# Who scales the odd head's probabilities: VectorE takes one head of each pair from GpSimd in two attention stages

## The chip, the cores and the metric

The kernel runs on one core of a Trainium2 chip. TensorE multiplies matrices (and here also transposes), ScalarE does exponentials and copies, VectorE and GpSimd do elementwise work. GpSimd works in SBUF only. The metric is the device time of one execution in microseconds (us), as the median of several runs.

## The reference, cut to what matters

The reference is two transformer blocks in float32 over 512 tokens, model width 1024. Each block has one attention that the change touches.

- Block 1: sparse attention with 8 heads of 64. Since there are only 8 key blocks and 16 would be selected, "selected" and "window" attention are both plain causal attention with a linear position bias, on keys and values of their own. So there are 8 heads x 2 branches. For each, `softmax(q k^T - slope*distance)` is multiplied by a sigmoid gate of the query and by the values. A third, compressed branch has 31 keys.
- Block 2: causal attention with 8 heads of 64 and a bias by distance: `softmax(q k^T / 8 + bias) v`, beside a 31-tap convolution whose output is normalised and joined with it.

A softmax row is `exp(s - max) / sum`. The change is about who multiplies a row of exponentials by `1/sum` (in block 1 by gate/sum).

## The kernel before

The program is one list of instructions per engine, in an order written by hand; engines meet at counting semaphores. An engine works its list in order, so an instruction that waits holds back all behind it.

Work in an attention stage goes by pairs of heads. `PAIRS` (block 1) has 32 entries `(qt, h, x)`: query tile `qt` from 3 down to 0, then heads `h, h+1` and branch `x`. `PAIRS2` (block 2) has 16. A pair of query tile `qt` has `(qt+1)*128` key columns: 512, 384, 256 and 128. `PER_QT` is 8 pairs per tile in block 1, and 4 in block 2. The even head of a pair is b=0, the odd head is b=1. The steps of pair p are:

1. `scores(p)` on TensorE writes two PSUM banks.
2. `top(p)` on VectorE (line 1395; block 2: 2140) adds bias and mask and finds the negated row maximum, as one custom instruction and a short read of its accumulator per head.
3. `probabilities(p)` on ScalarE (L1353; L2030) takes the exponentials into SBUF (`PR`; for the first two pairs `SQ` and `TMP`) and their row sums `LS`.
4. `factors(p)` on VectorE (L1403 and L1404; block 2: L2147) makes `RL` = 1/sum for both heads, in block 1 times the gate.
5. `nsa_pool` and the end of `conv_pool` on GpSimd (L1484; L2225) multiply both heads' rows by `RL`, even head first, each signalling `p_scaled` (`p2_scaled`).
6. `turn(p)` on TensorE (L329) transposes the scaled rows block by block, even head and then odd head.
7. `save_probs` (L1342; block 2 `save_pairs`, L1992) copies the transposed rows to SBUF. In block 1 VectorE copies the even head and ScalarE the odd one, in a few iterations ScalarE both; in block 2 ScalarE copies both.
8. `values(p)` on TensorE (L1260; L1907) multiplies by the values.

The loops over iteration i run these shifted against one another. On TensorE: `scores(i)`, `turn(i-2)`, `values(i-3)` in block 1; `turn(i-2)`, `scores(i+1)`, `values(i-3)` in block 2. On VectorE in block 1: `factors(i-1)`, `top(i)`, copy of pair i-2; a few iterations add parts of the compressed branch's softmax (L1453 to L1472) and the low halves of a finished query tile. On VectorE in block 2: `top(i, 0)`, `factors(i-1)`, `top(i, 1)`, one convolution tap (L2086). On ScalarE: exponentials of pair i and then the copies of pair i-2. So `top(i)` in block 1 stands behind `factors(i-1)`, which waits for ScalarE's exponentials of pair i-1, which wait for `top(i-1)`.

Two iterations of block 1 also carry `compressed_values` (L1269) on TensorE between `values` and the next `scores`. In block 2 two iterations stage weights (L302 on ScalarE, L309 on VectorE), and the first `values` of a query tile waits until ScalarE and VectorE have read out the accumulator of the tile before (L2036, L2153). GpSimd works off 49 additions of the convolution (L2217) before its first scaling of block 2.

Of the kernel before, what the change touches and what calls it, by code (L numbers as in the profile page):

```python
# [24 lines left out]
ALU = mybir.AluOpType  # L25
# [3 lines left out]
P = 128  # L29
# [72 lines left out]
def build(nc, wstream, xT, pT, cols_d, ident_d, causal_d, consts_d, cneg_d, c01_d, near_d,  # L102
          wsm_d, w1k_d, w1v_d, w2_d, bias2_d, out):
    with ExitStack() as ctx:
# [3 lines left out]
        def sem(name):  # L108
            return ctx.enter_context(nc.semaphore(name))
# [973 lines left out]
        def gdn_pool(pool):  # L1083
# [28 lines left out]
        s_ps, s_max, p_ready, rl_ready, p_scaled, pt_ps, o2_ps, acc_ps = (sem(n) for n in (  # L1112
            "s_ps", "s_max", "p_ready", "rl_ready", "p_scaled", "pt_ps", "o2_ps", "acc_ps"))
        pt_sb = [sem(f"pt_sb{b}") for b in range(2)]
        yb_hi, yb_lo = (sem(n) for n in ("yb_hi", "yb_lo"))
        gate_ready, mix_sum, mix_hi, mix_lo = (sem(n) for n in (
            "gate_ready", "mix_sum", "mix_hi", "mix_lo"))
# [105 lines left out]
        def nsa_pe(pe):  # L1223
# [12 lines left out]
            def turn(p):  # L1236
                qt, h, x = PAIRS[p]
                for b in range(2):
                    pe.wait_ge(p_scaled, 2 * p + b + 1)
                    if p:  # L1240
                        pe.wait_ge(pt_sb[b], p)
                    else:
                        bank_read(pe, "nv", b)
                    for kt in range(qt + 1):
                        last = turned(ps[:, 4 + b, kt * P:(kt + 1) * P], probs(p, b)[:, kt * P:(kt + 1) * P], ident[:, :])
                    last.then_inc(pt_ps, 1)
# [139 lines left out]
        def nsa_dve(dve, own):  # L1386
            vec = nc.vector
# [10 lines left out]
            def factors(p):  # L1398
                qt, h, x = PAIRS[p]
                dve.wait_ge(p_ready, 2 * p + 2)  # L1400
                if p >= 4:
                    dve.wait_ge(p_scaled, 2 * (p - 4) + 2)
                own.link(vec.reciprocal(RL[:, p % 4, :], LS[:, p % 4, :]))  # L1403
                vec.tensor_tensor(RL[:, p % 4, :], RL[:, p % 4, :], SG[:, qt, 9 + 3 * h + x:13 + 3 * h + x:3],  # L1404
                                  ALU.mult).then_inc(rl_ready, 1)

            def save_lo(q):
                qt = T - 1 - q
# [69 lines left out]
        def nsa_pool(pool):  # L1478
            for p in range(len(PAIRS)):
                n = (PAIRS[p][0] + 1) * P  # L1480
                pool.wait_ge(rl_ready, p + 1)
                for b in range(2):
                    x = probs(p, b)[:, 0:n]
                    nc.gpsimd.tensor_scalar(x, x, RL[:, p % 4, b:b + 1], None, ALU.mult).then_inc(p_scaled, 1)  # L1484

        def mix_gate(pe, b, i):
            weights_ready(pe, "mix", i, b)
# [339 lines left out]
        def ple_dve(dve):  # L1827
# [14 lines left out]
            "rl2_ready", "p2_scaled", "pt2_ps", "o3_ps", "y2_hi", "y2_lo"))  # L1842
        pt2_sb = [sem(f"pt2_sb{b}") for b in range(2)]
        ug_ready, prod_ready = (sem(n) for n in ("ug_ready", "prod_ready"))
        taps_begun, tap_done, last_tap_done, mu_ps, centred, csq_ready = (sem(n) for n in (
            "taps_begun", "tap_done", "last_tap_done", "mu_ps", "centred", "csq_ready"))
        var_ps, var_ready, var_root, var_rec, var_rows, normed, cu_ready, cu_hi, cu_lo = (sem(n) for n in (
            "var_ps", "var_ready", "var_root", "var_rec", "var_rows", "normed", "cu_ready", "cu_hi", "cu_lo"))
        PAIRS2 = [(qt, h) for qt in reversed(range(T)) for h in range(0, NH, 2)]
        PER_QT2 = len(PAIRS2) // T  # L1850
        ITER2 = range(2, len(PAIRS2) + 3)
# [20 lines left out]
        def blk2_pe(pe):  # L1872
# [13 lines left out]
            def turn(p):  # L1886
                qt, h = PAIRS2[p]
                if p == 0:
                    pe.wait_ge(tap_done, WHOLE)
                for b in range(2):  # L1890
                    pe.wait_ge(p2_scaled, 2 * p + b + 1)
                    if p:
                        pe.wait_ge(pt2_sb[b], p)
                    for kt in range(qt + 1):
                        last = turned(ps[:, 4 + b, kt * P:(kt + 1) * P], PR2[:, p % 3, b, kt * P:(kt + 1) * P], ident[:, :])
                    last.then_inc(pt2_ps, 1)
# [14 lines left out]
                last.then_inc(o3_ps, 1)  # L1911

            def norm_rows():
                pe.wait_ge(var_rec, 1)
                for t in range(T):
                    last = nc.tensor.matmul(ps[:, 7, t * P:(t + 1) * P], VC[:, t:t + 1].to_broadcast([P, P]),
                                            ident[:, :], start=True, stop=True)
                last.then_inc(var_rows, 1)
# [23 lines left out]
            def norm_mean():  # L1942

                pe.wait_ge(tap_done, len(TAPS))
                pe.wait_ge(last_tap_done, len(LATE_TAPS))
                for c in range(CC):
                    last = nc.tensor.matmul(ps[:, 7, :], ones[:, :], CU[:, c, :], start=c == 0, stop=c == CC - 1)
                last.then_inc(mu_ps, 1)

            def norm_var():  # L1950

                pe.wait_ge(csq_ready, CC)
                for c in range(CC):
                    for t in range(T):
                        last = nc.tensor.matmul(ps[:, 7, t:t + 1], UG[:, c, t * P:(t + 1) * P], ones[:, 0:1],
                                                start=c == 0 and t == 0, stop=c == CC - 1 and t == T - 1)
                last.then_inc(var_ps, 1)

            turn(0)
            scores(2)  # L1960
# [112 lines left out]
        def blk2_dve(dve, own):  # L2073
# [69 lines left out]
            def factors(p):  # L2143
                dve.wait_ge(p2_ready, 2 * p + 2)
                if p >= 4:
                    dve.wait_ge(p2_scaled, 2 * (p - 4) + 2)
                vec.reciprocal(RL2[:, p % 4, :], LS2[:, p % 4, :]).then_inc(rl2_ready, 1)  # L2147

            def save_lo(q):
                qt = T - 1 - q  # L2150
# [25 lines left out]
                    stage_lo(dve, "v2", 0, (i - I_STAGE - 1) // 2, True)  # L2176
                taps(1)
            save_lo(T - 1)
            dve.wait_ge(mu_ps, 1)
            own.link(vec.tensor_scalar(TMP[:, 0, :], ps[:, 7, :], 1.0 / 512, None, ALU.mult))  # L2180
            for c in range(CC):
                vec.tensor_tensor(CU[:, c, :], CU[:, c, :], TMP[:, 0, :], ALU.subtract).then_inc(centred, 1)
            dve.wait_ge(var_ps, 1)
            vec.tensor_scalar(VC[:, :], ps[:, 7, 0:T], 1.0 / 512, 4 * LN_EPS, ALU.mult, ALU.add).then_inc(var_ready, 1)
            dve.wait_ge(var_root, 1)
            vec.reciprocal(VC[:, :], VC[:, :]).then_inc(var_rec, 1)
            dve.wait_ge(var_rows, 1)
            for c in range(CC):
                vec.tensor_tensor(CU[:, c, :], CU[:, c, :], ps[:, 7, :], ALU.mult).then_inc(normed, 1)
# [22 lines left out]
        def conv_pool(pool):  # L2212
            for k, (j, c) in enumerate(LATE_TAPS):
                pool.wait_ge(prod_ready, k + 1)
                if j:
                    pool.wait_ge(last_tap_done, k)
                    nc.gpsimd.tensor_tensor(CU[:, c, :], CU[:, c, :], PT2[:, k // 2 % 2, k % 2, :], ALU.add).then_inc(last_tap_done, 1)  # L2217
                else:
                    nc.gpsimd.memset(B2[:, c:c + 1], 0.0).then_inc(last_tap_done, 1)
            for p in range(len(PAIRS2)):  # L2220
                n = (PAIRS2[p][0] + 1) * P
                pool.wait_ge(rl2_ready, p + 1)
                for b in range(2):
                    x = PR2[:, p % 3, b, 0:n]
                    nc.gpsimd.tensor_scalar(x, x, RL2[:, p % 4, b:b + 1], None, ALU.mult).then_inc(p2_scaled, 1)  # L2225

        def down2_act(act):
            def chunk(m, par, last, bank):
# [351 lines left out]
```

## Time and profile before

| | |
|---|---|
| three timed runs | 1582.62, 1585.09, 1585.92 us (median 1585.09) |
| span of the profiled execution, first to last instruction | 1580.2 us |
| granted TensorE clock over the span, share of full | 0.981 |
| TensorE matmul / weight load busy | 96% / 78% |
| VectorE, ScalarE, GpSimd busy | 55%, 41%, 14% |
| attention of block 1 | about 284 to 361 us |
| attention of block 2 | about 1095 to 1150 us |

The span is that of one execution, taken under the profiler; its own device time is not recorded apart from its span. The timed runs hold, beside the span, what lies before the first and behind the last instruction: the median is 4.9 us over the span. Matmul ends in the trace are modelled, so two matmuls in a row overlap a little. In the timeline a VectorE instruction likewise starts up to 0.1 us before the recorded end of the one before, where nothing is waited for.

### The profile page before, as it was taken

Reading aid. Unit: us, or ns where it says so; the run is one execution under the profiler, and the core shown is the slowest. Engines: PE = TensorE matmul, PEld = TensorE weight load, DVE = VectorE, ACT = ScalarE, POOL = GpSimd, SP = SyncE. Lnnn points to the kernel's source line nnn. Section 1 sums busy time; section 2 is a strip of 40 time slices with the busy share of each in tenths; the row PEclk is TensorE's granted clock in tenths of the full one; section 3 lists DMA queues with packets and bytes.
Section 4 is the critical chain, followed back from the end, with each engine's and each line's share of the span. In section 5 each row is a group of like instructions: output and inputs, shape, how many; then the busy total and the mean of one; then the engine's idle time right before and its main releaser. Section 6 shows DMA issues by size and latency. Waiting matters only on the chain. (4 is left out here: it accounts for less than half of the span.)

```text
span 1580.2 us, 21770 instructions
## 1 busy us (share of the span) xinstructions
PE 1518.0 (96%) x8438; PEld 1239.6 (78%) x8438; DVE 863.9 (55%) x1296; ACT 641.0 (41%) x936; POOL 217.1 (14%) x195
## 2 busy tenths in 40 slices
PE   6999999999999899999999998999899999999998
PEld 5778988667888787888888876876578888888886
DVE  5755456773444577676733266797635544443232
ACT  5454422562333344344432155454744443442221
POOL 0005000780000000000000001388700000000000
PEclk9999999999999899999999998999889999999999
DMA  5210042001223213223232233121102232322221
GB/s 203 91 54 16 2 174 73 21 2 61 96 87 130 80 54 106 106 80 106 81 106 91 91 126 107 54 102 58 54 28 80 106 106 80 106 95 77 92 91 72
DMA packets 22534, 132.17 MB, mean 84 GB/s; under 512 B 2480, under 2 KB 2864, under 8 KB 12224
## 3 DMA queue, kind: packets, MB, share of 16 engines
q1 hardware_dynamic: 20672, 123.48, 22.8%
q0 software_dynamic: 928, 6.36, 1.1%
q10 hardware_dynamic: 864, 1.36, 0.2%
q8 instruction: 49, 0.80, 0.2%
q14 instruction: 21, 0.17, 0.0%
HBM read 129.09 MB, written 2.10 MB: 83 GB/s over the span
## 5 line engine op out<-in xcount | busy, mean ns | idle before, releaser
L322 PE MATMUL ps<-AH,whi 128*128 128x512 f32 x1280 | 506.2, 395 | 29.8 <-DVE wlo L2273 12.6
L324 PE MATMUL ps<-AH,wlo 128*128 128x512 f32 x1280 | 501.9, 392 | 0.0
L323 PE MATMUL ps<-AL,whi 128*128 128x512 f32 x1280 | 501.9, 392 | 0.0
L309 DVE TENSOR_TENSOR wlo<-raw,whi 128x2048 fp32r<-128x2048 f32 (+3 forms) x124 | 252.2, 2034 | 261.0 <-ACT whi L302 260.6
L322 PEld LDWEIGHTS ps<-AH,whi 128*128 128x128 f32 x1280 | 242.7, 190 | 85.9 <-issue 21.4
L324 PEld LDWEIGHTS ps<-AH,wlo 128*128 128x128 f32 x1280 | 242.5, 189 | 51.4
L323 PEld LDWEIGHTS ps<-AL,whi 128*128 128x128 f32 x1280 | 242.7, 190 | 49.8 <-issue 0.2
L302 ACT ACTIVATE whi<-raw 128x2048 fp32r<-128x2048 f32 (+3 forms) x124 | 210.4, 1696 | 175.2 <-PE ps L324 175.2
L322 PE MATMUL ps<-HH,whi 128*128 128x512 f32 x352 | 136.9, 389 | 0.0
L323 PE MATMUL ps<-HL,whi 128*128 128x512 f32 x352 | 136.9, 389 | 0.0
L324 PE MATMUL ps<-HH,wlo 128*128 128x512 f32 x352 | 136.9, 389 | 0.0
L2217 POOL TENSOR_TENSOR CU<-CU,PT 128x512 f32<-128x512 f32 x49 | 76.3, 1556 | 10.1 <-ACT PT L2007 3.9
L322 PEld LDWEIGHTS ps<-HH,whi 128*128 128x128 f32 x352 | 66.1, 188 | 13.8
L323 PEld LDWEIGHTS ps<-HL,whi 128*128 128x128 f32 x352 | 66.1, 188 | 13.8
L324 PEld LDWEIGHTS ps<-HH,wlo 128*128 128x128 f32 x352 | 66.1, 188 | 13.5
L1484 POOL TENSOR_SCALAR PR<-PR,RL 128x384 f32<-128x384 f32 (+3 forms) x60 | 63.5, 1076 | 16.6 <-DVE RL L1404 16.3
L2264 POOL TENSOR_TENSOR hT<-CG,RR 128x512 f32<-128x512 f32 x2 | 2.5, 1267 | 426.5 <-ACT RR L2259 426.5
L2335 POOL DMA_DIRECT2D XF<-pT x1 | 0.8, 772 | 431.5 <-PE ps L324 431.5
L329 PE MATMUL ps<-ident,PR 128*128 128x128 f32 x224 | 40.4, 298 | 11.4 <-ACT PT L1992 5.2
L329 PEld LDWEIGHTS ps<-ident,PR 128*128 128x128 f32 x224 | 24.8, 145 | 32.3 <-issue 14.9
L2086 DVE SCALAR_TENSOR_TENSOR ps<-UG,cols,ps 128x512 f32<-128x512 f32 x67 | 47.6, 748 | 0.5
L1353 ACT ACTIVATE PR<-ps,NM 128x384 f32<-128x384 f32 (+3 forms) x60 | 30.5, 513 | 27.3 <-DVE NM L1395 27.2
(383 smaller groups left out, 1923.5 us busy)
## 6 DMA issues: line engine op xcount, KB each, us to landing
raw<-wstream SPq DMA_DIRECT2D x78, 1024.0 KB, 4.8
raw<-wstream SPq DMA_DIRECT2D x32, 704.0 KB, 4.1
raw<-wstream SPq DMA_DIRECT2D x16, 768.0 KB, 4.4
hT<-xT SPq DMA_DIRECT2D x4, 512.0 KB, 8.1
raw<-wstream SPq DMA_DIRECT2D x4, 512.0 KB, 3.7
W1k<-w1k_d POOLq DMA_DIRECT2D x1, 2048.0 KB, 11.4
W1v<-w1v_d POOLq DMA_DIRECT2D x1, 2048.0 KB, 18.3
BT<-bias_d POOLq DMA_DIRECT2D x1, 1024.0 KB, 5.6
```

The source lines that it names most:

```text
L302: nc.scalar.activation(WH[b][:, 0:n], RAW[b][:, 0:n], ACT.Copy).then_inc(w_hi_done, 1)
L309: nc.vector.tensor_tensor(WL[b][:, 0:n], RAW[b][:, 0:n], WH[b][:, 0:n].bitcast(F32), ALU.subtract).then_inc(w_lo_done, 1)
L322: nc.tensor.matmul(out_, WH[b][:, w], xh[:, k, :], start=start and k == 0, stop=False)
L323: nc.tensor.matmul(out_, WH[b][:, w], xl[:, k, :], start=False, stop=False)
L324: last = nc.tensor.matmul(out_, WL[b][:, w], xh[:, k, :], start=False, stop=stop and k == n - 1)
L329: return nc.tensor.transpose(out_, x, eye)
L1353: nc.scalar.activation(probs(p, b)[:, 0:n], ps[:, u % 4, 0:n], ACT.Exp, bias=NM[:, u % 4, :], scale=-1.0, accum_out=LS[:, p % 4, b:b + 1]) ...
L1484: nc.gpsimd.tensor_scalar(x, x, RL[:, p % 4, b:b + 1], None, ALU.mult).then_inc(p_scaled, 1)
L2086: ins = vec.scalar_tensor_tensor(to, src, w, acc(c), ALU.mult, ALU.add)
L2217: nc.gpsimd.tensor_tensor(CU[:, c, :], CU[:, c, :], PT2[:, k // 2 % 2, k % 2, :], ALU.add).then_inc(last_tap_done, 1)
L2264: nc.gpsimd.tensor_tensor(hT[:, m, :], OUT_TMP[n], RR[:, :], ALU.mult).then_inc(out_pooled, 1)
L2335: pool.dma_start(PX, pT.rearrange("(c p) s -> p c s", p=P)).then_inc(p_landed, 16)
```

## The change

For the odd head the multiplication moves from GpSimd to VectorE. VectorE does it as a `tensor_scalar` in SBUF, in place, directly behind the instruction that makes `RL`, after a wait for that instruction's own semaphore. It signals a new semaphore `odd_scaled`, which both attentions count on (32 pairs and then 16). GpSimd keeps the even head. `turn` waits for `odd_scaled` before the odd head and for `p_scaled` (now one count per pair) before the even head. To have a semaphore to spare, two pairs of semaphores of block 2's convolution norm are merged: `mu_ps` and `var_ps` into `norm_ps`, and `var_rec` into `var_ready`; the waits count accordingly.

```
@@ turn, block 1 (block 2 likewise)
-                    pe.wait_ge(p_scaled, 2 * p + b + 1)
+                    pe.wait_ge(odd_scaled if b else p_scaled, p + 1)
@@ factors, block 1
                 dve.wait_ge(p_ready, 2 * p + 2)
                 if p >= 4:
-                    dve.wait_ge(p_scaled, 2 * (p - 4) + 2)
+                    dve.wait_ge(p_scaled, p - 3)
                 own.link(vec.reciprocal(RL[:, p % 4, :], LS[:, p % 4, :]))
                 vec.tensor_tensor(RL[:, p % 4, :], RL[:, p % 4, :], SG[...], ALU.mult).then_inc(rl_ready, 1)
+                dve.wait_ge(rl_ready, p + 1)
+                y = probs(p, 1)[:, 0:(qt + 1) * P]
+                vec.tensor_scalar(y, y, RL[:, p % 4, 1:2], None, ALU.mult).then_inc(odd_scaled, 1)
@@ nsa_pool (conv_pool likewise with PR2, RL2, p2_scaled)
                 pool.wait_ge(rl_ready, p + 1)
-                for b in range(2):
-                    x = probs(p, b)[:, 0:n]
-                    nc.gpsimd.tensor_scalar(x, x, RL[:, p % 4, b:b + 1], None, ALU.mult).then_inc(p_scaled, 1)
+                x = probs(p, 0)[:, 0:n]
+                nc.gpsimd.tensor_scalar(x, x, RL[:, p % 4, 0:1], None, ALU.mult).then_inc(p_scaled, 1)
@@ factors, block 2
                 vec.reciprocal(RL2[:, p % 4, :], LS2[:, p % 4, :]).then_inc(rl2_ready, 1)
+                dve.wait_ge(rl2_ready, p + 1)
+                y = PR2[:, p % 3, 1, 0:(PAIRS2[p][0] + 1) * P]
+                vec.tensor_scalar(y, y, RL2[:, p % 4, 1:2], None, ALU.mult).then_inc(odd_scaled, 1)
@@ norm of the convolution: merged semaphores
-                pe.wait_ge(var_rec, 1)
+                pe.wait_ge(var_ready, 2)
-            dve.wait_ge(mu_ps, 1)
+            dve.wait_ge(norm_ps, 1)
-            dve.wait_ge(var_ps, 1)
+            dve.wait_ge(norm_ps, 2)
```

## Rows read from the trace of the kernel before

**Rows 1.** Stretch, length, busy PE, PEld, DVE, ACT, POOL, clock, DMA: block 1's attention.

```profile
284.00:362.00 78.00, 73.49 (x639) 47.66 (x638) 55.58 (x219) 47.25 (x163) 63.47 (x60) 1.00 0.04 12
```

**Rows 2.** What TensorE waited for, attention of block 1: total, times, longest.

```profile
PE ps L329 <- POOL PR L1484: 2.6, 10, 0.5
```

**Rows 3.** What TensorE waited for, attention of block 2.

```profile
PE ps L329 <- ACT PT L1992: 5.2, 6, 2.1
...
PE ps L329 <- POOL PR L2225: 1.7, 3, 0.8
```

**Rows 4.** Timeline of VectorE, block 1: start, length, instruction, idle before it.

```profile
293.82 0.70 DVE L1395 CUSTOM_DVE_ANT_0 ps<-ps,NEAR 128x512 f32<-128x512 f32 x1 [1.12 <-PE ps L1233]
...
296.29 0.16 DVE L1404 TENSOR_TENSOR RL<-RL,SG 128x2 f32<-128x2 f32 x1
296.92 0.70 DVE L1395 CUSTOM_DVE_ANT_0 ps<-ps,NEAR 128x512 f32<-128x512 f32 x1 [0.47 <-PE ps L1233]
...
323.20 0.57 DVE L1395 CUSTOM_DVE_ANT_0 ps<-ps,NEAR 128x384 f32<-128x384 f32 x1 [0.17 <-PE ps L1233]
...
325.32 0.16 DVE L1404 TENSOR_TENSOR RL<-RL,SG 128x2 f32<-128x2 f32 x1
325.65 0.57 DVE L1395 CUSTOM_DVE_ANT_0 ps<-ps,NEAR 128x384 f32<-128x384 f32 x1 [0.17 <-PE ps L1233]
...
333.75 0.43 DVE L1395 CUSTOM_DVE_ANT_0 ps<-ps,NEAR 128x256 f32<-128x256 f32 x1 [1.59 <-PE ps L1233]
...
341.33 0.16 DVE L1404 TENSOR_TENSOR RL<-RL,SG 128x2 f32<-128x2 f32 x1
341.41 0.42 DVE L1395 CUSTOM_DVE_ANT_0 ps<-ps,NEAR 128x256 f32<-128x256 f32 x1
...
343.19 0.16 DVE L1404 TENSOR_TENSOR RL<-RL,SG 128x2 f32<-128x2 f32 x1
...
351.31 0.29 DVE L1395 CUSTOM_DVE_ANT_0 ps<-ps,NEAR 128x128 f32<-128x128 f32 x1
...
352.74 0.16 DVE L1404 TENSOR_TENSOR RL<-RL,SG 128x2 f32<-128x2 f32 x1
```

**Rows 5.** Groups by shape, VectorE: busy, mean ns of one.

```profile
L955 DVE TENSOR_SCALAR SG<-SG 128x128 f32<-128x128 f32 x1 | 0.2, 227 | 1.7 <-ACT SG L847 1.7
L1342 DVE COPY PT<-ps 128x128 f32<-128x128 f32 x8 | 2.3, 287 | 0.9 <-PE ps L329 0.9
L2180 DVE TENSOR_SCALAR TMP<-ps 128x512 f32<-128x512 f32 x1 | 0.7, 692 | 4.2 <-PE ps L1947 4.2
L2131 DVE TENSOR_SCALAR V<-ps,cols 128x512 f32<-128x512 f32 x4 | 2.8, 746 | 5.6 <-PE ps L1937 5.6
```

**Rows 6.** Groups by shape, GpSimd in block 2's attention.

```profile
L2225 POOL TENSOR_SCALAR PR<-PR,RL 128x512 f32<-128x512 f32 x8 | 12.4, 1568 | 2.7 <-DVE RL L2147 2.7
...
L2225 POOL TENSOR_SCALAR PR<-PR,RL 128x128 f32<-128x128 f32 x8 | 4.7, 606 | 3.8 <-DVE RL L2147 3.8
```

**Rows 7.** VectorE and GpSimd at once: timelines, and GpSimd's instruction of line 1484 at 288.8.

```profile
966.35 2.39 POOL L2209 TENSOR_TENSOR BT<-BT,MB 128x1024 f32<-128x1024 f32 x1
...
966.87 2.43 DVE L1832 SCALAR_TENSOR_TENSOR E<-GP,E 128x512 f32<-128x512 f32 x1 [0.74 <-ACT GP L1798]
...
1104.82 1.56 POOL L2225 TENSOR_SCALAR PR<-PR,RL 128x512 f32<-128x512 f32 x1 [2.67 <-DVE RL L2147]
...
1105.23 0.82 DVE L2089 SCALAR_TENSOR_TENSOR ps<-UG,cols,CU 128x512 f32<-128x512 f32 x1
...
288.34 1.22 DVE L1456 TENSOR_TENSOR SC<-SC,SX 128x1024 f32<-128x1024 f32 x1
...
L1484 POOL TENSOR_SCALAR PR<-PR,RL x1: 2189/2189/2189, 288.8 to 288.8; 128x512 f32<-128x512 f32 x1
```

**Rows 8.** Busy time and granted clock (PEclk) in block 2's attention, stretches of 4 us.

```profile
1130.00:1134.00 4.00, 1.27 (x8) 0.70 (x8) 1.50 (x5) 3.91 (x10) 3.31 (x4) 0.92 0.63 246
1134.00:1138.00 4.00, 3.54 (x22) 2.64 (x24) 4.00 (x11) 1.42 (x6) 0.23 (x1) 0.50 0.09 16
```

More of the change, by code:

```diff
@@ L1114, in build @@
         pt_sb = [sem(f"pt_sb{b}") for b in range(2)]
+        odd_scaled = sem("odd_scaled")
         yb_hi, yb_lo = (sem(n) for n in ("yb_hi", "yb_lo"))
@@ L1844, in build @@
         ug_ready, prod_ready = (sem(n) for n in ("ug_ready", "prod_ready"))
[L1845 to L1848, printed above, removed]
+        taps_begun, tap_done, last_tap_done, norm_ps, centred, csq_ready = (sem(n) for n in (
+            "taps_begun", "tap_done", "last_tap_done", "norm_ps", "centred", "csq_ready"))
+        var_ready, var_root, var_rows, normed, cu_ready, cu_hi, cu_lo = (sem(n) for n in (
+            "var_ready", "var_root", "var_rows", "normed", "cu_ready", "cu_hi", "cu_lo"))
         PAIRS2 = [(qt, h) for qt in reversed(range(T)) for h in range(0, NH, 2)]
@@ L1890, in turn @@
                 for b in range(2):
-                    pe.wait_ge(p2_scaled, 2 * p + b + 1)
+                    pe.wait_ge(odd_scaled, len(PAIRS) + p + 1) if b else pe.wait_ge(p2_scaled, p + 1)
                     if p:
@@ L1947, in norm_mean @@
                     last = nc.tensor.matmul(ps[:, 7, :], ones[:, :], CU[:, c, :], start=c == 0, stop=c == CC - 1)
-                last.then_inc(mu_ps, 1)
+                last.then_inc(norm_ps, 1)
             def norm_var():
@@ L1956, in norm_var @@
                                                 start=c == 0 and t == 0, stop=c == CC - 1 and t == T - 1)
-                last.then_inc(var_ps, 1)
+                last.then_inc(norm_ps, 1)
             turn(0)
@@ L2145, in factors @@
                 if p >= 4:
-                    dve.wait_ge(p2_scaled, 2 * (p - 4) + 2)
+                    dve.wait_ge(p2_scaled, p - 3)
                 vec.reciprocal(RL2[:, p % 4, :], LS2[:, p % 4, :]).then_inc(rl2_ready, 1)
+                dve.wait_ge(rl2_ready, p + 1)
+                y = PR2[:, p % 3, 1, 0:(PAIRS2[p][0] + 1) * P]
+                vec.tensor_scalar(y, y, RL2[:, p % 4, 1:2], None, ALU.mult).then_inc(odd_scaled, 1)
             def save_lo(q):
@@ L2182, in blk2_dve @@
                 vec.tensor_tensor(CU[:, c, :], CU[:, c, :], TMP[:, 0, :], ALU.subtract).then_inc(centred, 1)
-            dve.wait_ge(var_ps, 1)
+            dve.wait_ge(norm_ps, 2)
             vec.tensor_scalar(VC[:, :], ps[:, 7, 0:T], 1.0 / 512, 4 * LN_EPS, ALU.mult, ALU.add).then_inc(var_ready, 1)
             dve.wait_ge(var_root, 1)
-            vec.reciprocal(VC[:, :], VC[:, :]).then_inc(var_rec, 1)
+            vec.reciprocal(VC[:, :], VC[:, :]).then_inc(var_ready, 1)
             dve.wait_ge(var_rows, 1)
@@ L2222, in conv_pool @@
                 pool.wait_ge(rl2_ready, p + 1)
-                for b in range(2):
-                    x = PR2[:, p % 3, b, 0:n]
-                    nc.gpsimd.tensor_scalar(x, x, RL2[:, p % 4, b:b + 1], None, ALU.mult).then_inc(p2_scaled, 1)
+                x = PR2[:, p % 3, 0, 0:n]
+                nc.gpsimd.tensor_scalar(x, x, RL2[:, p % 4, 0:1], None, ALU.mult).then_inc(p2_scaled, 1)
         def down2_act(act):
```

## The prediction

> **What bounds the kernel now.** I read the busy time by stretch first. In block 1's attention TensorE is busy 73.5 of 78 us, GpSimd 63.5, VectorE 55.6 [rows 1]. GpSimd is fuller here than anywhere else, so the change looks aimed at a bottleneck. The second view is what TensorE waited for: GpSimd's scaling costs it 2.6 us in ten short waits in block 1 and 1.7 us in three in block 2 [rows 2, 3]. That is the most that relieving GpSimd gives back at once: 4.3 us, 0.3% of the span. In block 2 ScalarE's copies cost it more, 5.2 us [rows 3].
>
> The third view is the timeline of VectorE, and it decides. In block 1 VectorE goes round a chain: `top(i)`, exponentials of pair i on ScalarE, `factors(i)`, and behind that in VectorE's list `top(i+1)`. Where nothing else holds it, `top` starts 0.08 us behind the start of L1404 (341.33 to 341.41) [rows 4]. So the chain's own length is L1404's start minus `top`'s start, plus 0.08, to be set against the pitch that the kernel has:
>
> - 512 columns: 296.29 - 293.82 + 0.08 = 2.55, pitch 3.10 (296.92 - 293.82), set by TensorE, for which VectorE waits 0.47.
> - 384: 325.32 - 323.20 + 0.08 = 2.20, pitch 2.45, TensorE again (wait 0.17).
> - 256: 343.19 - 341.41 + 0.08 = 1.86. The `top` at 341.41 waits for nothing: the chain is the pitch.
> - 128: 352.74 - 351.31 + 0.08 = 1.51, again without a wait.
>
> All from [rows 4]. The reader is to see that VectorE is half empty and is still on the path, because in each round it waits for ScalarE between `top` and `factors`.
>
> **The price of one scaling on VectorE.** The nearest row is L955, a `tensor_scalar` from SBUF to SBUF, 128 columns, 0.227 us; a copy of 128 columns out of PSUM takes 0.287 [rows 5]. From 128 to 512 columns the PSUM-source instructions grow from 0.287 to 0.692, 1.05 ns a column. L955 is 0.06 shorter than 0.287, about half of 128 columns at that rate. I take it that SBUF to SBUF runs two columns a step. A multiplier read from a tile rather than a constant adds 0.054 (0.746 against 0.692) [rows 5]. That makes 0.28 us for 128 columns, 0.35 for 256, 0.41 for 384, 0.48 for 512. The other end is one column a step: 0.34 to 0.75, as L2131 [rows 5].
>
> How much later is `top`? Today it starts 0.08 behind L1404's start. Then the scaling starts about 0.04 behind L1404's end (0.16 long), and `top` 0.08 before the scaling's end, so 0.12 plus the length behind L1404's start. The extra is the length plus 0.04: 0.52, 0.45, 0.39, 0.32 us for 512, 384, 256, 128 columns. In exchange GpSimd's pair falls from 3.1 to 1.6 us at 512 columns and from 1.2 to 0.6 at 128 [rows 6].
>
> **Block 1, on the profile's own clock.**
>
> - 512 columns: chain 2.55 + 0.52 = 3.07, still under TensorE's 3.10. Around 296 to 305 VectorE also does the compressed softmax and carries the path; there one or two scalings (0.5 each) are about repaid by GpSimd's waits that go. I take +0.1.
> - 384: 2.20 + 0.45 = 2.65 against 2.45, +0.20 a round, and full 0.4 in the first and last: +1.4 until TensorE does `compressed_values`, during which VectorE had waited 1.59 (at 333.75) [rows 4]. That wait swallows VectorE's lag, not TensorE's own, since `turn` waits for copies that are late too. I take +0.6.
> - 256: 1.86 + 0.39 against 1.86: +0.39 in five rounds, +0.55 in the two at the edges, 2.5; the second break gives back the lag of `top` beyond that of `turn`, which no longer waits for GpSimd: 0.85. +1.65.
> - 128: +0.32 in five rounds, +1.6. The last pair's odd head comes early and GpSimd's even head (0.61, later by the 0.25 for which VectorE holds it off) ends before two of them did: -0.2.
>
> Sum: 0.1 + 0.6 + 1.65 + 1.6 - 0.2 = +3.8 us. TensorE goes into dense products behind it, so the delay is kept.
>
> **Block 2.** Here `factors(i-1)` stands between `top(i, 0)` and `top(i, 1)`, a whole iteration behind its exponentials, so the chain has slack. TensorE's 1.7 us of waits for GpSimd go [rows 3]. Given back: the first odd scaling holds GpSimd up behind the convolution (0.5), and around the staged weights `top(i, 1)` is on the path and two scalings of 256 columns delay it (0.8). -1.7 + 0.5 + 0.8 = -0.4. The merged semaphores cost nothing: the counts are reached in the same order.
>
> **Does VectorE get the port?** The two engines can shut each other out [rows 7]. VectorE's L1832 took 2.43 beside GpSimd's L2209 and ended 0.56 after it: held off until GpSimd was through. GpSimd's scaling at 288.8 took 2.19 instead of 1.56, by the remainder of L1456. But L2089, with two SBUF inputs, began 0.41 us into GpSimd's scaling at 1104.82 and took 0.82 all the same [rows 7]: a GpSimd scaling lets go of the read side early. In the new kernel both start behind the same `RL`. VectorE should be first by some 0.05 us, and GpSimd, with half its work, should be idle by then. So I charge GpSimd, which has room, and not VectorE. The Trainium skill ("SBUF — State Buffer", Who interferes with whom) says that a `tensor_scalar` in the mode that uses both ports and a GpSimd instruction exclude each other, and that whichever issues first keeps the shared pair for its whole length. L1832's row agrees with that and L2089's does not. By the rule the sum stands if VectorE is first and becomes the third rival if it is not.
>
> **The sum.** +3.8 - 0.4 = +3.4 us: the profiled span would go from 1580.2 to 1583.6. The median stands 4.9 us over the span, so 1585.1 + 3.4 = 1588.5 us.
>
> **Rivals.**
>
> 1. *The scaling is hidden and GpSimd's waits go.* VectorE was idle 22 of 78 us [rows 1]; if `top` were not on the path, 2.6 + 1.7 would be saved: 1581. Against it: `top` at 341.41 waits for nothing. It decides if a scaling costs VectorE less than 0.1 us net. Taking in part of it, 1581 to 1585.
> 2. *One column a step.* The extras become 0.79, 0.66, 0.52, 0.38: the 512 chain passes TensorE's pitch (3.34 against 3.10, some +1.0 over four rounds), the 384 rounds grow by 0.2 and the 256 and 128 rounds by 0.13 and 0.06. Block 1 is +6.5, the kernel +6: 1591.
> 3. *GpSimd gets the port first and VectorE is held off.* If only while GpSimd reads (0.4 us at 512, by L2089's row, a quarter of it at 128) it adds about 6: 1594. If to GpSimd's end, each round adds 0.6 to 1.6 more, some 28 rounds: +30, 1615.
> 4. *TensorE's clock.* It fell to half (0.50) around 1133, behind a stretch in which TensorE was busy 1.27 of 4 us and ScalarE 3.91 [rows 8]. If it stays up in block 2, about 20 us at half clock shrink, and I estimate -5: 1583.5. If the longer rounds of block 1 bring it down there as well, some 20 rounds bound by TensorE at half its speed add 8: 1597. For the second speaks that TensorE will be idle a third of each 128-column round.
>
> **How the numbers follow.** Chances: forecast 0.50; rival 1 0.13; rival 2 0.12; rival 3 0.11 (two thirds of it the short hold); rival 4, clock kept, 0.07, clock lost, 0.07. The forecast is likeliest, and its own range, from errors of half a microsecond in each of the four steps, is 1586 to 1591. For eight in ten I leave out the fully held case, the best of rival 1 and part of the lost clock: 1582.5 to 1596. A change under 0.2%, 3.2 us, is what a measurement of this kernel can hardly tell from none. The forecast lies on that edge, its errors lean upward (a delay meets more waits than I followed), so it gives 0.30 slower and 0.20 same. Rivals 2, 3 and the lost clock give 0.28 slower and 0.02 same; rival 1 0.08 faster and 0.05 same; the kept clock 0.03 faster and 0.04 same. Together: faster 0.11, same 0.31, slower 0.58.
>
> **What would show it.** In block 1 `top` at 128 columns should come every 1.83 us instead of 1.51, at 256 columns every 2.25, at 384 every 2.65, at 512 still 3.1. The new instruction should take 0.28 to 0.48 us; 0.34 to 0.75 is rival 2; lengths that end with GpSimd's instruction are rival 3. GpSimd's even heads should be longer by about the scaling's length, and waits of TensorE for GpSimd nearly gone. I am wrong in the main step if `top` keeps its pitch at 256 and 128 columns, and wrong by the clock if PEclk differs from 1.00 in block 1 or from 0.50 around 1134 to 1154 in block 2.

## The result, and the profile after

The changed kernel takes 1587.14 us (1586.09 to 1589.44), the kernel before, timed beside it, 1583.58 (1579.62 to 1585.92). The ratio is 1.0024, 95% interval [1.0015, 1.0033], so the change costs 3.6 us by the medians, 2.4 to 5.2 by the interval. The prediction was 1588.5 us. It was made on an earlier median of before, 1585.09; as a difference it said +3.4. The profiled execution of the changed kernel took 1586.27 us, with a span of 1584.5 us. That leaves 1.8 us outside the span, and so it is in every run timed here. The profiled execution of the kernel before, with its span of 1580.2 us, then took about 1582.0 us (an estimate). So of the 4.9 us by which the earlier median stood over that span, some 3.1 are a profiled execution that was faster than the median. This moves the forecast's absolute value and not its difference.

Busy time by stretch, the 78 us of block 1's attention (PE, PEld, DVE, ACT, POOL, clock, DMA), to be set against [rows 1]:

```profile
284.00:362.00 78.00, 72.31 (x614) 45.91 (x612) 63.27 (x247) 46.03 (x161) 37.13 (x30) 0.96 0.02 9
```

GpSimd lost 26 us of work in this stretch, VectorE took on 8. Two things have to be noticed beside that: TensorE got less done in the stretch (614 records against 639; a few records can be missing), and its clock is no longer 1.00.

What TensorE waited for in block 1's attention, and then in block 2's (total, times, longest), against [rows 2, 3]:

```profile
PE ps L329 <- ACT PT L1343: 3.7, 10, 1.5
PE ps L329 <- DVE PT L1343: 0.3, 2, 0.2
```

```profile
PE ps L329 <- ACT PT L1995: 6.5, 6, 2.6
PE ps L1910 <- DVE AL L2159: 3.1, 2, 2.2
PE ps L329 <- POOL PR L2230: 0.4, 1, 0.4
```

The kernel before has this line for ScalarE's copies in block 1:

```profile
PE ps L329 <- ACT PT L1342: 1.5, 2, 1.0
```

The waits for GpSimd went as intended, 2.6 us to none and 1.7 to 0.4. They didn't turn into time, since the waits for ScalarE's copies grew, from 1.5 to 3.7 us in block 1 and from 5.2 to 6.5 in block 2. In ScalarE's list these copies stand behind the exponentials, which wait for `top`.

The timeline of VectorE in block 1, against [rows 4]. L1409 is the new scaling, L1396 is `top`, L1405 makes `RL`:

```profile
321.40 0.56 DVE L1396 CUSTOM_DVE_ANT_0 ps<-ps,NEAR 128x384 f32<-128x384 f32 x1
...
323.52 0.16 DVE L1405 TENSOR_TENSOR RL<-RL,SG 128x2 f32<-128x2 f32 x1
323.71 0.42 DVE L1409 TENSOR_SCALAR PR<-PR,RL 128x384 f32<-128x384 f32 x1
324.05 0.56 DVE L1396 CUSTOM_DVE_ANT_0 ps<-ps,NEAR 128x384 f32<-128x384 f32 x1
...
340.86 0.42 DVE L1396 CUSTOM_DVE_ANT_0 ps<-ps,NEAR 128x256 f32<-128x256 f32 x1
...
343.09 0.42 DVE L1396 CUSTOM_DVE_ANT_0 ps<-ps,NEAR 128x256 f32<-128x256 f32 x1
...
356.78 0.29 DVE L1396 CUSTOM_DVE_ANT_0 ps<-ps,NEAR 128x128 f32<-128x128 f32 x1
...
358.20 0.16 DVE L1405 TENSOR_TENSOR RL<-RL,SG 128x2 f32<-128x2 f32 x1
358.40 0.29 DVE L1409 TENSOR_SCALAR PR<-PR,RL 128x128 f32<-128x128 f32 x1
358.60 0.29 DVE L1396 CUSTOM_DVE_ANT_0 ps<-ps,NEAR 128x128 f32<-128x128 f32 x1
```

`top` has no bracket behind it in these rounds: it waits for nothing but its place in VectorE's list. Its pitch is 2.65 us at 384 columns (324.05 - 321.40), 2.23 at 256 and 1.82 at 128, where it had been 2.45, 1.86 and 1.51. From the first `top` to the last it is 94.59 us (264.01 to 358.60), before 91.17 (266.18 to 357.35): +3.42.

The new instruction by shape, and GpSimd's even heads by shape (busy, mean ns), the latter against [rows 6]:

```profile
L1409 DVE TENSOR_SCALAR PR<-PR,RL 128x384 f32<-128x384 f32 x8 | 3.4, 420 | 0.3
L1409 DVE TENSOR_SCALAR PR<-PR,RL 128x512 f32<-128x512 f32 x6 | 2.9, 486 | 0.2
L1409 DVE TENSOR_SCALAR PR<-PR,RL 128x256 f32<-128x256 f32 x8 | 2.8, 353 | 0.3
L1409 DVE TENSOR_SCALAR PR<-PR,RL 128x128 f32<-128x128 f32 x8 | 2.3, 286 | 0.3
```

```profile
L1487 POOL TENSOR_SCALAR PR<-PR,RL 128x512 f32<-128x512 f32 x6 | 11.1, 1858 | 17.5 <-DVE RL L1405 17.5
...
L1487 POOL TENSOR_SCALAR PR<-PR,RL 128x128 f32<-128x128 f32 x8 | 5.6, 696 | 9.2 <-DVE RL L1405 9.2
```

The part that the forecast did not have is at the end of block 1. Busy time and granted clock in stretches of 4 us, columns as in [rows 1], first the kernel before, then the changed one:

```profile
352.00:356.00 4.00, 3.52 (x26) 2.02 (x26) 2.93 (x19) 3.09 (x16) 3.04 (x6) 1.00 0.00 0
356.00:360.00 4.00, 3.13 (x22) 1.59 (x21) 2.11 (x15) 2.20 (x11) 3.34 (x6) 1.00 0.01 2
360.00:364.00 4.00, 3.75 (x24) 3.04 (x24) 0.29 (x1) 0.27 (x1) 0.21 (x1) 1.00 0.03 6
364.00:368.00 4.00, 4.00 (x21) 2.96 (x20) 0.00 (x0) 0.04 (x1) 0.00 (x0) 1.00 0.00 0
```

```profile
352.00:356.00 4.00, 2.99 (x23) 1.69 (x21) 3.08 (x18) 2.75 (x15) 1.39 (x2) 1.00 0.00 2
356.00:360.00 4.00, 3.65 (x17) 1.75 (x16) 2.71 (x17) 2.23 (x13) 1.39 (x2) 0.50 0.00 0
360.00:364.00 4.00, 3.91 (x18) 2.73 (x19) 0.94 (x4) 0.53 (x2) 0.70 (x1) 0.50 0.03 6
364.00:368.00 4.00, 4.00 (x15) 3.27 (x15) 0.00 (x0) 0.00 (x0) 0.00 (x0) 0.72 0.00 0
```

TensorE's clock fell from 2.4 to 1.2 GHz (1.00 to 0.50) at 356 us, behind a stretch in which it was busy 2.99 of 4 us, and came back near 366. In the last of these stretches 15 of the dense products' matmuls are recorded instead of 21. The first tanh of those products (ScalarE, start and length), first before, then after:

```profile
369.91 0.63 ACT L1516 ACTIVATE SQ<-SQ 128x512 f32<-128x512 f32 x1 [1.36 <-DVE SQ L1526]
```

```profile
373.16 0.63 ACT L1519 ACTIVATE SQ<-SQ 128x512 f32<-128x512 f32 x1 [1.36 <-DVE SQ L1529]
```

It comes 12.56 us after the last `top` before (369.91 - 357.35) and 14.56 after (373.16 - 358.60): +2.00 us beyond the chain's +3.42.

This gives marks at which all profiles can be compared. The third stretch ends with the last `top` of block 2, the fourth with the span:

| stretch, us | before | after |
|---|---|---|
| start to block 1's first `top` | 266.18 | 264.01 |
| first to last `top` of block 1 | 91.17 | 94.59 |
| to the first tanh | 12.56 | 14.56 |
| to block 2's last `top` | 773.59 | 774.45 |
| to the end | 436.70 | 436.89 |
| span | 1580.20 | 1584.50 |

The first row varies from execution to execution though its code is the same in all kernels: it lies between 263.5 and 268.2 us in the profiles of this study. The fourth lies between 771.6 and 775.5, with short falls of the clock in some profiles. So two single spans can't be compared to a microsecond. The second and third rows can: the second is 94.59 to 94.65 us in all four profiles with block 1 as in the changed kernel (one of them with repeated transposes), and 91.17 and 91.21 in the two with block 1 as before.

### The profile page after: what moved, and what is told of

Its sections match the earlier page's. It is cut to its first block and busy times, and to the rows that moved or that the text cites. A ratio compares the mean times of both kernels' runs of the same rounds, so it can differ in the third digit from the quotient of the medians.

```text
span 1584.5 us, 21770 instructions
## 1 busy us (share of the span) xinstructions
PE 1521.1 (96%) x8438; PEld 1241.8 (78%) x8438; DVE 882.7 (56%) x1344; ACT 641.5 (40%) x936; POOL 174.2 (11%) x147
## 5 line engine op out<-in xcount | busy, mean ns | idle before, releaser
L2089 DVE SCALAR_TENSOR_TENSOR ps<-UG,cols,ps 128x512 f32<-128x512 f32 x67 | 47.6, 748 | 0.5
L1487 POOL TENSOR_SCALAR PR<-PR,RL 128x384 f32<-128x384 f32 (+3 forms) x30 | 37.1, 1238 | 48.6 <-DVE RL L1405 48.6
```

The lines of the kernel that those rows point to most:

```text
L1487: nc.gpsimd.tensor_scalar(x, x, RL[:, p % 4, 0:1], None, ALU.mult).then_inc(p_scaled, 1)
L2089: ins = vec.scalar_tensor_tensor(to, src, w, acc(c), ALU.mult, ALU.add)
```

## Experiments

All times are medians, each with its ratio to the kernel before run on the same chip. That kernel's median was 1583.56 us beside the two runs of one block alone, the price alone and the first run of the later place. It was 1584.03 beside the relief alone, the changed kernel again, its filled gaps and the later place in block 1 alone, and 1583.33 beside the other four. The ratio is not quite that of the two medians; the two can differ by 0.1%. "Block 1's attention" below means the second row of the table, "the way to the tanh" the third.

### One block alone

Block 1 changed and block 2 as before:

```
@@ block 2: turn, factors, conv_pool as in the kernel before
-                    pe.wait_ge(odd_scaled, len(PAIRS) + p + 1) if b else pe.wait_ge(p2_scaled, p + 1)
+                    pe.wait_ge(p2_scaled, 2 * p + b + 1)
```

> Only block 1's attention has the change, block 2's is as before. Chain theory: the whole loss is here, +3.8 us against the kernel before (+3 to +6, the upper part if TensorE's clock falls at the stage's end as it did in the profile after), and top comes every 2.65, 2.24 and 1.83 us at 384, 256 and 128 columns. Rival, noise of the clock elsewhere: the pitches are the same but the time is within 1 us of before.

Measured: 1587.9 us, ratio 1.0033 [1.0020, 1.0045]. Block 1's attention takes 94.65 us, the way to the tanh 14.60: both as in the changed kernel.

Block 2 changed and block 1 as before (the same edit in `turn`, `factors` and `nsa_pool` of block 1):

> Only block 2's attention has the change. Chain theory: no chain is lengthened, so -0.4 us (-1.5 to +0.5), and TensorE's wait for GpSimd goes from 1.7 to about 0.4 us. Rival, VectorE's added work costs wherever it stands: +1 to +2 us.

Measured: 1584.05 us, ratio 1.0000 [0.9991, 1.0009]. Block 1's attention 91.21 us, the way to the tanh 12.56: both as before. The whole loss is in block 1, and block 2 gives nothing that can be measured: the interval is 1.4 us to either side, so the forecast -0.4 is neither confirmed nor excluded.

### The price alone, and the relief alone

VectorE gets an instruction where the scaling stands, while GpSimd still scales both heads:

```
@@ factors, block 1 of the kernel before
                 vec.tensor_tensor(RL[:, p % 4, :], ..., ALU.mult).then_inc(rl_ready, 1)
+                dve.wait_ge(rl_ready, p + 1)
+                vec.memset(FIL[:, 0:(240, 320, 384, 384)[qt]], 0.0)
```

> The kernel before, in which GpSimd still scales both heads, and in block 1 VectorE writes zeros to an unused tile where the changed kernel has the scaling (240, 320, 384, 384 columns, some 0.26 to 0.39 us, nothing read from SBUF). Price without relief. Chain theory: pitches of 1.8, 2.2, 2.6 us at 128, 256, 384 columns, and no gain from GpSimd: +4 to +5 us, slightly more than block 1 alone. Rival, the loss comes from GpSimd being held off by VectorE's use of the port: about 0, since nothing holds GpSimd here.

Measured: 1590.33 us, ratio 1.0048 [1.0035, 1.0061], 6.8 us over before by the medians, more than the expected 4 to 5. Block 1's attention takes 98.30 us (+7.1), with pitches of 2.70, 2.28 and 1.86 to 1.88 us. The way to the tanh is 14.22: the clock falls at this stage's end too (0.50 from 364 to 372 us). The memsets took 258 ns for the 128-column pairs, 325 for 256 and 378 for the others:

```profile
L1407 DVE MEMSET filler<- 128x384 f32 x14 | 5.3, 378 | 2.0
L1407 DVE MEMSET filler<- 128x320 f32 x8 | 2.6, 325 | 1.1
L1407 DVE MEMSET filler<- 128x240 f32 x8 | 2.1, 258 | 0.9
```

An instruction that computes nothing for anyone, in that place in the list, is enough to lengthen the rounds.

The other half: GpSimd scales the even head, nobody the odd one, in both blocks. This kernel leaves that factor out of the odd head's output.

```
@@ turn, both blocks (here block 1)
-                    pe.wait_ge(p_scaled, 2 * p + b + 1)
+                    pe.wait_ge(rl_ready if b else p_scaled, p + 1)
```

> GpSimd scales the even head only, and nobody scales the odd one (its probabilities go on unscaled, so this output leaves that factor out); the odd head's transposes wait for the factors themselves. It shows what taking the work from GpSimd is worth before its price on VectorE. Chain theory: GpSimd ended almost no wait, so the distances stay those of the kernel before (3.1, 2.46, 1.86, 1.50 us) and the gain is small, 1.5 to 4 us: 1579.5 to 1582. If GpSimd had set the pace, the distances shrink and it gains 6 us or more, under 1577.5.

Measured: 1579.0 us, ratio 0.9960 [0.9945, 0.9976]: 5.0 us under before, 1 us more than expected. Block 1's attention takes 88.95 us, -2.2 against before; the pitches stay 1.86 and 1.50 us at 256 and 128 columns. So the relief is worth 2.2 us in block 1's attention and the price 7.1. Together they would be +4.9 and the changed kernel shows +3.4: the two don't add. The trace of the price-only kernel shows where. Half of the 3.7 us by which its attention is longer than the changed kernel's, 1.9 us, comes in one round at the change from 512 to 384 columns. There `top` waits 1.98 us for TensorE against 0.53 in the changed kernel, while GpSimd does six scalings of 512 columns without a pause (302.73 to 312.41 us). In most of the other rounds it is 0.05 us: the memset is shorter than the scaling, but it starts 0.13 us behind the end of `RL`'s instruction instead of 0.03. Contention is a small part at most: GpSimd's instructions are no longer with the memsets than before at 256 columns (923 ns against 929), and 0.07 us longer at 512 (1735 against 1667).

### The changed kernel again

> The changed kernel once more, unchanged, beside the other three on one chip. My theory (block 1's chain, +3.4 us, and the clock's fall at its end): 1586.5 to 1589.5 us, 0.2 to 0.4% over the kernel before, distances between the tops of 2.65, 2.24 and 1.83 us in the 384, 256 and 128 rounds, and a granted clock of 0.50 somewhere between 355 and 370 us. If the clock is chance, it stays at 1.00 there this time.

Measured: 1587.56 us, ratio 1.0027 [1.0017, 1.0037]. Block 1's attention takes 94.61 us, the way to the tanh 14.71. The clock fell again, within the stretch from 356 to 360.

### TensorE's gaps filled

The changed kernel with the transposes of the last eight pairs of block 1 done three times over into the same place:

```
@@ turn, block 1 of the changed kernel
-                    for kt in range(qt + 1):
+                    for kt in list(range(qt + 1)) * (3 if qt == 0 else 1):
```

> The changed kernel, with the transposes of block 1's last eight pairs (128 columns) done three times over into the same place: the same result, four more transposes a pair on TensorE, which has 0.4 us a pair to spare there. Clock theory: the clock's fall at the end of block 1 comes from TensorE's gaps in this round; with the gaps filled it stays at 1.00 until the products behind it, the distances stay 1.83 us, and about 1 to 2 us comes back: 1585 to 1586.5 us, 0.05 to 0.15% under the changed kernel. Rival: the fall is not tied to these gaps, and the clock falls all the same; then 1587 to 1588.5 us. If the transposes are too much for the round, its distances grow beyond 1.9 us and the time is over 1588.

Measured: 1584.52 us, ratio 1.0004 [0.9993, 1.0014], 3.0 us under the changed kernel on the same chip. The same stretches as above:

```profile
352.00:356.00 4.00, 4.00 (x39) 2.91 (x39) 2.94 (x21) 2.64 (x12) 1.39 (x2) 1.00 0.02 6
356.00:360.00 4.00, 4.00 (x37) 2.64 (x35) 3.19 (x18) 2.25 (x13) 1.39 (x2) 1.00 0.00 0
360.00:364.00 4.00, 3.50 (x28) 2.25 (x26) 2.18 (x13) 1.64 (x9) 1.39 (x2) 1.00 0.00 0
```

And the first tanh:

```profile
373.48 0.63 ACT L1519 ACTIVATE SQ<-SQ 128x512 f32<-128x512 f32 x1 [1.36 <-DVE SQ L1529]
```

The clock stays at 1.00. Block 1's attention is 94.61 us, exactly as in the changed kernel, and the way to the tanh is 12.59 (373.48 - 360.89), as before the change. The 2.0 us are the clock's, and more useless work on TensorE got them back.

The timed runs bear this out. The granted clock, as a mean over the whole execution and over all timed runs on this chip, is 0.979 in the kernel before (35 runs), 0.976 in the changed kernel (11 runs) and 0.982 with the repeated transposes (11 runs). 0.0027 of 1585 us, the difference of the first two before rounding, is 4.3 us of full clock, or 9 us at half of it, about the length of the fall in the profile. So the fall belongs to the changed kernel and not to one profiled execution.

The medians moved by 1.0 us more than the 2.0. The fourth row of the table is 772.64 here, against 774.52 in the profile of the changed kernel on the same chip, because a fall of the clock near 1110 us is missing. Whether the extra transposes caused that is not shown. Something else has to be said of this run: it is only 0.5 us over the kernel before (-1.1 to +2.2), though its profile shows the attention 3.4 us longer. The control:

The kernel before with the same edit, where the clock had stayed up in this place anyway.

> A control: the kernel before, with the transposes of block 1's last eight pairs done three times over, as in the run that took 3 us off the changed kernel. In the kernel before the granted clock is 1.00 at the end of block 1 anyway. Clock theory: the extra transposes find nothing to give back, so 1583 to 1585 us, the same as the kernel before within 0.1%. Rival: the extra transposes gain by something else than the clock (spacing of the work); then this kernel is 2 to 3 us faster than before too, 1581 to 1582.

Measured: 1584.04 us, ratio 1.0007 [0.9998, 1.0017]. Block 1's attention is 91.78 us (+0.6: the transposes lengthen the 128-column rounds from 1.51 to 1.60 us), the way to the tanh 12.78 (+0.2). Extra transposes gain nothing by themselves. The median moved by +0.7 (-0.3 to +2.7), about what these two stretches cost, so the kernel before probably had little clock to regain here in its timed runs either. This profile has the fall of the clock near 1110 us too (0.83 from 1110 to 1120, fourth row 774.65), with block 2's code as before, so that fall is not the change's.

### The scaling one place later

Behind the next pair's `top` instead of ahead of it. Nothing is taken away but the place in VectorE's list.

```
@@ nsa_dve (block 2 likewise, behind top(i, 1))
             for i in ITER:
                 if 2 < i < len(PAIRS) + 1:
                     factors(i - 1)
                 if 2 < i < len(PAIRS):
                     top(i)
+                if 2 < i < len(PAIRS) + 1:
+                    scale_odd(i - 1)
```

> The changed kernel with the odd head's scaling moved down by one place in VectorE's list: in block 1 behind top(i) instead of in front of it, in block 2 behind top(i, 1). The work on each engine is the same. Chain theory: top comes at the pitch of the kernel before or less (1.86 and 1.51 us at 256 and 128 columns), since the scaling fills the time in which VectorE waits for ScalarE; GpSimd's waits stay gone; so the time is 1 to 3 us under the kernel before and 5 to 7 us under the changed one. Rival, VectorE's load: within 1 us of the changed kernel, +3 us. Second rival, the shared port: GpSimd is now in the middle of the even head when VectorE starts, so VectorE is held off until GpSimd's end, scalings take 0.5 to 0.9 us and half of the gain is lost.

Measured: 1580.95 us, ratio 0.9992 [0.9980, 1.0005]. Block 1's attention takes 90.42 us, 4.2 under the changed kernel and 0.75 under the kernel before. The pitch is back at 1.85 and 1.50 us in most rounds. VectorE does the same work as in the changed kernel; only `top` no longer stands behind it. It isn't wholly free: against the relief alone, 88.95 us, a scaling on VectorE costs 5.6 us of attention ahead of `top` and 1.5 behind it. The way to the tanh is 13.37, with a short fall of the clock (0.57 from 356 to 360 us). VectorE's scaling at 512 columns by its mean:

```profile
L1411 DVE TENSOR_SCALAR PR<-PR,RL 128x512 f32<-128x512 f32 x6 | 4.0, 667 | 0.0
```

One round at 256 columns, GpSimd's even head and VectorE's odd one:

```profile
340.67 0.92 POOL L1493 TENSOR_SCALAR PR<-PR,RL 128x256 f32<-128x256 f32 x1 [0.93 <-DVE RL L1405]
...
341.22 0.52 DVE L1411 TENSOR_SCALAR PR<-PR,RL 128x256 f32<-128x256 f32 x1
```

The price of the later place is here: GpSimd is in the middle of its scaling when VectorE starts, and VectorE's instruction ends at 341.74, 0.15 us after GpSimd's (341.59), 0.52 long instead of 0.35. It ends 0.28 us behind GpSimd's end at 512 columns, four times in six. VectorE can afford it in this place, since it is half idle and `top` is already out.

Not all of them are held to the end. In block 2 eight of the sixteen scalings begin early in GpSimd's, and all eight are through before it, GpSimd's first and then VectorE's:

```profile
1101.73 1.56 POOL L2241 TENSOR_SCALAR PR<-PR,RL 128x512 f32<-128x512 f32 x1 [3.17 <-DVE RL L2156]
...
1102.15 0.55 DVE L2161 TENSOR_SCALAR PR<-PR,RL 128x512 f32<-128x512 f32 x1
```

Block 1 alone:

> Block 1's odd head scaled by VectorE one place later, behind the next pair's two tops; block 2 as in the kernel before. Chain theory: the scaling is off the chain that repeats, so the distances are about 2.46 (at 512: 3.1), 1.86 and 1.50 us, the clock falls late or not at all, and the time is 1579 to 1583 us, at or under the kernel before. If what it gains comes from block 2 instead, this one is at 1583.5 and the one with both blocks is 2 to 3 us under it. Rival (VectorE is simply full): as slow as the changed kernel, 1587.

Measured: 1582.49 us, ratio 0.9995 [0.9983, 1.0008]. Block 1's attention takes 90.41 us, the way to the tanh 12.18. And with both blocks again:

> The kernel with both blocks' odd heads scaled on VectorE one place later, behind the next pair's two tops, once more: 1580 to 1582 us, 0.1 to 0.25% under the kernel before. If its first median was chance, it is at 1583.5.

Measured: 1582.05 us, ratio 0.9990 [0.9979, 1.0001]. Block 1's attention takes 90.42 us again, and the way to the tanh is 12.17, this time with the clock kept there. The two measurements of this kernel say 1 to 3 us under before, and both intervals hold 1: the change with its instruction in the right place is no loss, and a gain is not shown.

### Both together

The kernel with the later place, and the repeated transposes in block 1's last eight pairs:

> The same, with the last eight pairs of block 1 transposed three times over. In the profile without that, the clock fell to half at 356 us, as TensorE had gaps; from the first top to the first tanh of the products behind the attention it took 103.8 us, against 102.6 with the clock kept. Clock theory: the clock stays at 1.00 there and this stretch is 102.6 us, so 1 to 2 us under the one without: 1579 to 1581 us. Rival: four more transposes a pair lengthen the round of 1.50 us, where TensorE has little to spare, and it comes out even or slower.

Measured: 1580.12 us, ratio 0.9981 [0.9972, 0.9990]. Block 1's attention takes 90.87 us, the way to the tanh 12.59, together 103.46. The stretch that I had put at 102.6 came out 0.9 longer. Without the transposes it was 103.79 in the profile with the short fall and 102.59 in the one without it, so they cost nearly as much as they keep when the clock falls late. The median is 1.9 us under the one without, as forecast, but this stretch doesn't show where that comes from.

And repeated transposes in block 2 as well:

```
@@ turn, block 2
-                    for kt in range(qt + 1):
+                    for kt in list(range(qt + 1)) * (3, 2, 1, 1)[qt]:
```

> The same again, with the transposes of block 2 repeated as well: twice over in its four pairs of 256 columns, three times in those of 128. In block 2 the granted clock is 0.50 from about 1134 to 1158 us in every profile so far, as TensorE waits there for VectorE's and ScalarE's work between the groups of pairs. If fuller TensorE keeps the clock there too, the products behind block 2 start at full speed: up to 3 us more, 1576 to 1579. I expect little, since the gaps of 2 to 5 us between the groups stay, and nothing is repeated in them: within 1 us of the one with block 1 alone.

Measured: 1576.04 us (five runs), ratio 0.9956 [0.9941, 0.9971], 4.1 us under the one before it and 7.3 under the kernel before, the fastest of all. My expectation, within 1 us, was wrong. TensorE's busy time and clock at block 2's end, first with block 1's transposes alone, then with both:

```profile
1140.00:1150.00 10.00, 8.43 (x50) 0.67 0.11 45
1150.00:1160.00 10.00, 10.00 (x37) 0.94 0.00 0
```

```profile
1140.00:1150.00 10.00, 8.74 (x56) 1.00 0.00 0
1150.00:1160.00 10.00, 10.00 (x56) 1.00 0.01 2
```

The clock still falls near 1130 us but is back at 1.00 by 1140, and the dense products start at full speed: 56 records from 1150 to 1160 instead of 37. From block 2's last `top` to the end it is 434.0 us, against 436.15 with block 1 alone and 436.3 to 436.9 in all the other profiles. The fourth row is 0.4 us longer (771.99 against 771.57). So 1.7 us of the 4.1 are seen in block 2 and behind it; for the rest no place is shown. That the clock is better is no accident of one execution: its mean over the execution is 0.984 to 0.988 in the five timed runs, and 0.979 to 0.982 in the eleven with block 1's transposes alone.

## Why the prediction was right

**What bounds the kernel.** Right, and the experiments show the step that mattered: VectorE is half idle and its chain is on the path. Against the kernel before, the same work in the same amount lengthens block 1's attention by 3.4 us ahead of `top` and shortens it by 0.75 behind it. GpSimd, 81% busy there [rows 1], had been no bottleneck: with half its work gone and no price paid, the attention is 2.2 us shorter, the size of the 2.6 us of waits in [rows 2].

Rival 1, the hidden scaling, is out for the change as made; with the scaling one place later most of it came true (5.6 us of price became 1.5).

**The price of one scaling.** Forecast 0.48, 0.41, 0.35, 0.28 us; measured 0.486, 0.420, 0.353, 0.286. From 128 to 512 columns that is 0.52 ns a column, two columns a step; rival 2 (one column a step) is out. The reading of L955 against a copy from PSUM [rows 5] held.

**The pitches.** Forecast 3.1, 2.65, 2.25, 1.83; measured 3.07, 2.65, 2.23, 1.82. `top` starts 0.40 us behind L1405's start at 128 columns (358.60 - 358.20), forecast 0.12 plus the length, 0.40.

**Block 1's sum.** Forecast +3.8 at an unchanged clock, measured +3.42 from first to last `top`. The lag of `top` behind the kernel before, counted from the first `top`, shows the terms apart (the forecast's -0.2 comes behind the last `top`):

| place | forecast | measured |
|---|---|---|
| before the first break (TensorE does `compressed_values`) | +1.5 | +0.87 |
| behind it | +0.7 | +0.23 |
| before the second break | +3.2 | +2.52 |
| behind it | +2.35 | +1.83 |
| last `top` | +3.95 | +3.42 |

So the terms of 256 and 128 columns came out (+1.60 for 1.65, +1.59 for 1.6), and the breaks gave back a little less than I took (0.64 and 0.69 for 0.8 and 0.85). The term that was mis-sized is the early one, 0.5 us too high. There was a third place where the wait swallows the lag, the change from 512 to 384 columns. The `top` there, before and after:

```profile
308.19 0.56 DVE L1395 CUSTOM_DVE_ANT_0 ps<-ps,NEAR 128x384 f32<-128x384 f32 x1 [1.86 <-PE ps L1233]
```

```profile
305.68 0.57 DVE L1396 CUSTOM_DVE_ANT_0 ps<-ps,NEAR 128x384 f32<-128x384 f32 x1 [0.53 <-PE ps L1234]
```

The changed kernel goes into this round 0.52 us behind and comes out 0.35 ahead. The forecast -0.2 for the end was nothing: with the clock kept, the way to the tanh is 12.59 us against 12.56.

**Block 2.** Forecast -0.4. The fourth row of the table gives -0.95 where neither profile has the fall near 1110 us (772.64 against 773.59) and -0.2 where both have it (774.45 against 774.65). With block 2 alone changed the ratio was 1.0000, and its fourth row is the longest of all, 775.49, with a longer fall at that place (0.56 and 0.59 from 1106 to 1114). So nothing on record shows the -0.4 either way.

**The port.** Right in the direction: VectorE's scaling starts 0.05 to 0.06 us ahead of GpSimd's in every one of the 30 pairs of block 1's attention from 284 us on, and runs its unhindered time. GpSimd's even head is 0.29 us longer at 512 columns (1.858 against 1.568) and 0.09 at 128, less than the scaling's own length, which I had named. In block 2 the first scaling took 0.83 us beside GpSimd's additions of the convolution, and the other 15 were unhindered. Rival 3 is out for this order of the instructions.

The weighing was half right: I had taken from L2089 [rows 7] that a GpSimd scaling lets go early. The later place, where GpSimd is first, shows both. In block 1, 16 of 30 scalings end 0.28, 0.21, 0.14 and 0.09 us behind GpSimd's end at 512, 384, 256 and 128 columns. At 512 that is the column time of the instruction (512 x 0.52 ns = 0.27), so they did nothing until GpSimd was through. But three of the 30, and eight of the 16 in block 2, began inside a GpSimd scaling and ended 0.3 to 0.6 us before it. What decides is when VectorE comes: at 512 columns those that began 0.28 to 0.82 us behind GpSimd's start passed, and those at 1.08 were held to the end. At 384 columns 0.14 to 0.59 passed and 0.81 was held, at 256 columns 0.15 and 0.28 passed and 0.55 was held. Two of the GpSimd scalings in block 1 were 0.20 and 0.13 us longer for it, those in block 2 were not. The other profiles with the later place repeat this. The Trainium skill ("SBUF — State Buffer", Who interferes with whom) says that whoever issues first has the shared pair for the whole instruction; the 16 agree, the 11 don't, and the measurement decides. The forecast stood on GpSimd being second, and that held.

**The clock.** This is the step that failed in part. Rival 4 had it as an exclusive alternative of 7%: lost in block 1, +8 over some 20 rounds. What came is a short version on top of the forecast: down at 356 us, when nearly all rounds are over, +2.0 us, shown by filling the gaps. I had named the reason (TensorE idle a third of each 128-column round; in the profile it was busy 2.99 of 4 us) and then not put a small size on it. In block 2 it was at half for some 20 us, as it had been before.

With this term the sum is 3.4 + 2.0 - (0.2 to 0.95) = 4.5 to 5.2 us, at the upper end of the measured 2.4 to 5.2. So +3.6, close to the forecast +3.4, is luck in part. The sum left out 2.0 us for the clock, and the medians show 1 to 1.5 us less than the stretches of the profiles add up to.

**What stays open.** Where the medians get those microseconds. By their medians the kernels stand nearer to the kernel before, or further under it, than their second and third rows say, and mostly by 1 to 3 us. With the gaps filled it is +0.5 us, where the rows say +3.5. With the later place in both blocks it is -2.6 and -1.3, where they say 0.1 and -1.1. With the relief alone it is -5.0, where they say -1.2 (-2.2 for the attention and +1.0 for the clock, which falls in it too), beside -1.1 in the last two rows. The control, +0.7 where they say +0.8, doesn't have this. It is also open why the repeated transposes in block 2 gave 4.1.

## What to carry to other kernels

Before moving work to the emptier engine, look at what stands next in that engine's list and whether it waits for anything. Here an instruction ahead of one that waits for nothing cost its whole length in nearly every round, however idle the engine was on average; one place later it cost about a quarter of that (1.5 of 5.6 us). And when a stage gets slower, look at TensorE's clock at its end: a stage that left TensorE gaps handed the dense work behind it a halved clock. Repeating idempotent transposes in those gaps gave 3.0 us in block 1 of the changed kernel and 4.1 in block 2, of which 2.0 and 1.7 were located; where the clock had not fallen it cost up to 0.9.

## What the hardware showed that I had not expected

- How long the two engines exclude each other depends on when the second one comes, and it is less than the whole instruction. VectorE's two-input L2089 passed in the middle of a GpSimd scaling in 0.82 us [rows 7], and so did 11 of VectorE's `tensor_scalar` in SBUF. Those that came later in GpSimd's instruction were held until it ended (above).
- TensorE's clock went down behind a stretch with busy 2.99 of 4 us and stayed up with extra transposes that made it 4.00 of 4, at the same pitch of the rounds. With 3.13 of 4 in the kernel before it stayed up as well. The busy time of such a stretch doesn't tell the cases apart: of the three profiles with block 1's scaling behind `top` and no extra transposes, one had 3.03 and a short fall behind it (0.57 from 356 to 360), and another had 3.02 and none. The Trainium skill ("TensorE: Matmul & The Clock Gate", Part 1: The HAM clock gate) has the clock set by how busy TensorE has been recently; these runs agree in direction.
